# Reordered norms, convolution taps and tails in a 35,000-instruction two-block network on one core

## The diff under test

No product and no byte of weights is added or dropped; what moves is the order, and some work goes from one engine to another.

- **Taps.** `TAPS` now counts single instructions (one tap of one of four tiles). 24 of the 124 stand ahead of the q chunks, on tiles 0 and 1, while the second half of the convolution's input is computed; 9 follow each q chunk (were 12), 7 each k chunk (were 8), 12 each of three v chunks.
- **q and k norms.** The sums of squares come from ScalarE's `Square` with `accum_out`, 16 instructions of 64 columns a chunk; VectorE's `tensor_reduce` is gone.
- **The convolution's norm** (root, inverse, product, SiLU, split) moves into the attention loop; the second column sum is interleaved with the first scores.
- **Modulation of layer 0.** Chunks come in pairs of shift and scale (`ADA_ORDER`), so the first columns of `h` are made before the last chunk; one `w_in` chunk is loaded ahead of the last.
- **Entry of each norm.** A one-column `Sqrt` is issued ahead of the squares; the shifted value is written as the high half directly, and VectorE forms the low half from shift, value and high half.
- **Second block.** A slice of `conv_rest` moves behind two products; the GELU gates read PSUM; the last products of the LRU wait by pairs; `acc_chunks` waits for one pair of tiles at a time in the last down chunks; in the last layer norm the product with the gain comes before the root.

```diff
-TAPS = [[3, 3, 3, 3, 2, 2, 2, 2, 4, 4, 3], [1, 1, 1, 1, 3, 3, 3, 3, 4, 4, 7]]
+TAPS = [[14, 10, 9, 9, 9, 9, 7, 7, 7, 7, 12, 12, 12], [6, 6, 1, 1, 1, 1, 10, 10, 10, 10, 22, 23, 23]]
+ADA_ORDER = [0, 4, 1, 5, 2, 6, 3, 7]
...
# VectorE, convolution input
+                early = (TAPS[l][0] + TAPS[l][1]) // 2
+                tap_order = ([(tap, m) for pair in ((0, 1), (2, 3)) for tap in range(early) for m in pair]
+                             + [(tap, m) for tap in range(early, CONV_K) for m in range(CT)])
...
                 for half in range(2):
...
                     chunk(2)
+                    if half:
+                        conv_taps(0)
+                    next_lo()
+                    if half:
+                        conv_taps(1)
...
# VectorE, q and k chunks
-                    dve.wait_ge(qk_squared, t.next("qk_squared"))
-                    dve.tensor_reduce(small[:, 0:4 * n], qsq[:, 0:n, :].rearrange("p t (g d) -> p (t g) d", d=QK),
-                                             AX.X, ALU.add).then_inc(qk_ssq, t.one("qk_ssq"))
                     dve.wait_ge(qk_root, t.next("qk_root"))
                     recip(small[:, 16:16 + 4 * n])
...
-                    conv_taps(tap, tap + TAPS[l][c])
-                    tap += TAPS[l][c]
+                    conv_taps(2 + c)
...
# ScalarE, q and k chunks
-                    f(qsq[:, 0:n, :], qs[:, c % 2, 0:n, :], ACT.Square).then_inc(qk_squared, t.one("qk_squared"))
+                        for g in range(CC // QK):
+                            r = slice(QK * g, QK * g + QK)
+                            last = f(qsq[:, tt, r], qs[:, c % 2, tt, r], ACT.Square,
+                                     accum_out=small[:, 4 * tt + g:4 * tt + g + 1])
+                    last.then_inc(qk_squared, t.one("qk_squared"))
...
# TensorE, between v and attention
-                column_sums(lambda k: zc[:, k, 0:TX], CT, TX, psum[:, 6, :], "zc_ready")
-                gemm_M(a_bank, hH, hL, 4, lambda: column_sums(
-                    lambda k: zsq[:, k, 0:TX], CT, TX, psum[:, 7, :], "zsq_ready"))
+                gemm_M(d_bank, hH, hL, 4, lambda: column_sums(
+                    lambda k: zc[:, k, 0:TX], CT, TX, psum[:, 6, :], "zc_ready"))
...
+                moved_a()
+                z_square_sum(0)
+                moved_d()
                 scores(0)
+                for k in range(1, CT):
+                    z_square_sum(k)
                 scores(1)
-                moved_a()
-                pe.wait_ge(z_normed, t.next("z_normed", CT))
...
# VectorE, attention loop
+                    if i in z_root_at(segs):
+                        invert_root(z_root_at(segs).index(i))
+                    if i in z_normed_at(segs):
+                        norm_z(z_normed_at(segs).index(i))
+                    if 2 <= i - z_split_at(segs) < CT + 2:
+                        low_z(i - z_split_at(segs) - 2)
...
# ScalarE, entry of each norm
+                    if k == 0:
+                        f(ssq[:, 0:1], eps6, ACT.Sqrt)
                     act.wait_ge(d_free, d0 + k + 1)
                     f(square[:, k, 0:T], xT[:, k, 0:T], ACT.Square).then_inc(square_ready, t.one("square_ready"))
...
-                        last = f(mix[:, k, c], mix[:, k, c], ACT.Identity,
+                        last = f(hH[:, k, c], mix[:, k, c], ACT.Identity,
                                  bias=mods[:, l, 3 * KT * which + k, v:v + 1])
-                    last.then_inc(y_ready, t.one("y_ready"))
-                    split_own(k, T)
+                    last.then_inc(h_hi, t.one("h_hi"))
...
# TensorE, second block
-            for k0 in (0, 2):
+            for k0 in (0, 2, 4):
                 acc_chunks(xcH, xcL, [k0], ready="o_split")
-            acc_chunks(xcH, xcL, [4, 6], final=True, ready="o_split")
+            acc_chunks(xcH, xcL, [6], final=True, ready="o_split")
...
-                ff_tiles()
-                ff_tiles()
-                acc_chunks(ffH2, ffL2, [0, 2], final=True)
+                acc_chunks(ffH2, ffL2, [0, 2], final=True, each=ff_tiles)
...
# VectorE, hybrid mixer
-            conv_rest(8, d_before["cx", 2])
+            conv_rest(8, d_before["cx", 2], [0])
...
+            conv_rest(8, d_before["cx", 2], [1, 2])
```

More of the change, by code:

```diff
@@ L155, in chunk_plan @@
         if l == 0:
-            cols("w_ada", l, 0, ADA_FIRST)
+            for c in ADA_ORDER[:-1]:
+                cols("w_ada", l, c * CC, 1)
+            cols("w_in", l, CONV_W, 1)
+            cols("w_ada", l, ADA_ORDER[-1] * CC, 1)
         for half in range(2):
+            if l or half:
+                cols("w_in", l, CONV_W + half * CC, 1)
             cols("w_in", l, half * CC, 1)
-            cols("w_in", l, CONV_W + half * CC, 1)
         cols("w_in", l, D, 4)
@@ L548, in units_of, with z_root_at, z_normed_at, z_split_at @@
             return [(h, q) for h in range(HEADS) for q in range(2 * segs)]
+        def z_root_at(segs):
+            return [2 + 3 * j for j in range(4)] if segs == 2 else [2, 3]
+        def z_normed_at(segs):
+            return [13 + 2 * m for m in range(CT)] if segs == 2 else [5 + m for m in range(CT)]
+        def z_split_at(segs):
+            return 21 if segs == 2 else 10
         def fills_of(l):
@@ L568, in _ @@
                 sp.dma_start(raw[:, s, :], a["weights"][s]).then_inc(chunk_landed[s], 16)
-            for n in range(RAW, ADA_FIRST):
+            for n in range(RAW, UNROLLED):
+                if n == ADA_FIRST + 2:
+                    sp.dma_start(rows[:, :], a["rows"]).then_inc(rows_loaded, 16)
                 sp.wait_ge(chunk_used, n + 1 - RAW)
                 sp.dma_start(raw[:, n % RAW, :], a["weights"][n]).then_inc(chunk_landed[n % RAW], 16)
-            sp.dma_start(rows[:, :], a["rows"]).then_inc(rows_loaded, 16)
-            with sp.Fori(ADA_FIRST // RAW, CHUNKS // RAW) as j:
+            with sp.Fori(UNROLLED // RAW, CHUNKS // RAW) as j:
                 for s in range(RAW):
@@ L670, in first_gemm @@
                         each(k)
-                low.then_inc(chunk_used, 1)
+                low.then_inc(chunk_used, frees)
                 t.up("g", 2)
@@ L735, in mlp, with modulation @@
                 down(1, each)
-            def modulation(out):
+            def modulation(out, done=chunk_used):
                 n, slot = t.n.get("chunk", 0), t.slot("chunk", RAW)
@@ L745, in modulation @@
                               tile_position=(0, j))
-                last.then_inc(chunk_used, 1)
+                last.then_inc(done, 1)
                 t.up("chunk")
@@ L765, in spread_row @@
                     def spread_row(s):
+                        c, pair = ADA_ORDER[s], s // 2
+                        if s % 2 == 0 and pair == 2:
+                            pe.wait_ge(gains_ready, 1)
                         pe.wait_ge(ada_saved, t.next("ada_saved"))
-                        for n in range(2 * s, 2 * s + 2):
-                            last = mm(psum[:, 4, 2 * n:2 * n + 2], mod_rows[:, n * P:n * P + P], con("pick"),
+                        for n in range(2 * c, 2 * c + 2):
+                            last = mm(psum[:, MOD_BANKS[pair], 2 * n:2 * n + 2], mod_rows[:, n * P:n * P + P], con("pick"),
                                       start=True, stop=True)
-                        return last
+                        if s % 2:
+                            last.then_inc(mods_done, t.one("mods_done"))
                     pe.wait_ge(cond_silu, t.next("cond_silu"))
-                    for s in range(ADA_FIRST):
+                    for s in range(ADA_FIRST - 1):
                         modulation(d_bank()[:, 0:CC])
@@ L781, in _ @@
                             spread_rms(TA)
-                    spread_row(ADA_FIRST - 1).then_inc(mods_done, t.one("mods_done"))
+                    spread_row(ADA_FIRST - 2)
+                    t.up("chunk")
+                    modulation(d_bank()[:, 0:CC], ada_last)
+                    spread_row(ADA_FIRST - 1)
+                    t.up("chunk", -2)
                 for half in range(2):
                     if half == 0:
-                        first_gemm(d_bank, hH, hL, TX)
-                    else:
-                        gemm_T(d_bank, hH, hL, TX)
-                    gemm_T(a_bank, hH, hL, TX)
+                        if l == 0:
+                            pe.wait_ge(gains_ready, 3)
+                        first_gemm(a_bank, hH, hL, TX, frees=2 if l == 0 else 1)
+                        t.up("chunk", 1 if l == 0 else 0)
+                    else:
+                        gemm_T(a_bank, hH, hL, TX)
+                    gemm_T(d_bank, hH, hL, TX)
                 def turn(c, tts):
@@ L922, in residual, with acc_chunks @@
                    start=k % 4 == 0, stop=False)
-            def acc_chunks(H, L, k0s, final=False, ready=None):
-                ws = [[w.rearrange("p (k n) -> p k n", k=2) for w in open_chunk()] for _ in k0s]
+            def acc_chunks(H, L, k0s, final=False, ready=None, each=None):
```

(147 more changed lines are left out.)

211 lines of the change are left out of this document (114 added, 97 removed).

## What the kernel has to compute

```
first_block, 2 layers, for x (and for the context in layer 0):
    sx, ax, gx, ... = split(silu(c) @ w_ada + b_ada, 6)
    h    = rmsnorm(x, norm1_g) * (1 + ax) + sx
    u, q, k, v, gates = split(h @ w_in)
    z    = u[:, :512] * sigmoid(u[:, 512:])
    z    = depthwise_conv(z, 31 taps) + b_dw
    zc   = silu(layernorm(z, conv_ln_g, conv_ln_b))
    attn = softmax differences of rmsnorm(q), rmsnorm(k) with rope, times v, 8 heads
    x   += gx * ((g_conv * (zc @ w_conv_out) + g_attn * (attn @ w_attn_out)) @ w_out)
    x   += gx2 * relu(modulate(rmsnorm(x)) @ w_mlp1)^2 @ w_mlp2
second_block, 2 layers (a hybrid of sliding window and delta rule; an RG-LRU):
    x = layer_norm(alpha * x + mixer(x)); x = layer_norm(alpha * x + relu(x @ w1)^2 @ w2)
    RG-LRU mixer: (scan(conv(x @ w_in_a)) * gelu(x @ w_in_b)) @ w_out
```

## Baseline

| what | us |
|---|---|
| median of three runs (2173.40 to 2175.98) | 2174.09 |
| profiled execution, its own time | 2172.95 |
| its span | 2171.2 |
| TensorE matmuls busy | 2041.7 (94%) |
| VectorE busy | 1403.8 (65%) |
| ScalarE busy | 977.3 (45%) |
| chain of work that ended last: TensorE / VectorE / ScalarE | 76% / 16% / 5% |
| mean granted TensorE clock | 0.97 of full speed |

### Its profile

The page is one execution under the profiler, slowest core; times in us unless marked ns, Lnnn a source line. Parts: engine busy times, 40 slices in busy tenths (PEclk is TensorE's granted clock), DMA queues, the critical chain, the costliest instruction groups (busy, mean ns, idle before and its releaser), DMA issues.

```text
span 2171.2 us, 35612 instructions
## 1 busy us (share of the span) xinstructions
PE 2041.7 (94%) x13834; PEld 1797.3 (83%) x13834; DVE 1403.8 (65%) x2190; ACT 977.3 (45%) x1590; POOL 161.0 (7%) x174
## 2 busy tenths in 40 slices
PE   5998799999899999989989989999999999979998
PEld 4898666888688888879967989999898998878997
DVE  5499798534455555578967667776756455775554
ACT  3334276323523232365356464445824444574442
POOL 0000000000010000000000003223120111000110
PEclk8999999999999999999999999999999999999999
DMA  7222166222122222224246545554202555443553
GB/s 295 98 78 78 59 239 228 97 97 95 61 97 97 97 97 97 97 98 137 78 154 217 186 144 185 183 193 173 104 21 78 177 190 193 158 154 118 191 180 110
DMA packets 40891, 294.51 MB, mean 136 GB/s; under 512 B 4544, under 2 KB 4544, under 8 KB 5456
## 3 DMA queue, kind: packets, MB, share of 16 engines
q1 hardware_dynamic: 40464, 290.73, 37.4%
q0 software_dynamic: 320, 2.26, 0.3%
HBM read 291.93 MB, written 1.05 MB: 135 GB/s over the span
## 4 chain that ended last, share of the span: by engine, by line
PE 76%; DVE 16%; ACT 5%; DMA 2%; issue 1%; POOL 0%; SPq 0%; ACTq 0%; DVEq 0%; POOLq 0%
PE psum L624 17%; PE psum L626 17%; PE psum L625 17%; DVE zc L2068 6%; PE psum L936 3%; PE psum L940 3%; PE psum L937 3%; DVE weights_lo L1845 3%; PE psum L1144 2%; PE psum L744 2%; PE psum L825 2%; PE psum L664 1%; PE psum L847 1%; ACT weights_hi L1281 1%; DMA raw_weights<-in_weights 1%; PE psum L665 1%
## 5 line engine op out<-in xcount | busy, mean ns | idle before, releaser
L1845 DVE TENSOR_TENSOR weights_lo<-raw_weights,weights_hi 128x2048 fp32r<-128x2048 f32 x225 | 512.5, 2290 | 173.1 <-ACT weights_hi L1281 172.7
L1281 ACT ACTIVATE weights_hi<-raw_weights 128x2048 fp32r<-128x2048 f32 x225 | 428.3, 1908 | 156.0 <-DMA raw_weights<-in_weights 149.4
L1916 DVE SCALAR_TENSOR_TENSOR xT<-psum,mods,xT 128x256 f32<-128x256 f32 x408 | 181.0, 479 | 199.5 <-PE psum L626 196.1
L624 PE MATMUL psum<-h_hi,weights_hi 128*128 128x512 f32 (+1 forms) x832 | 280.9, 338 | 0.3 <-ACT ff L1371 0.3
L626 PE MATMUL psum<-h_lo,weights_hi 128*128 128x512 f32 (+1 forms) x832 | 279.2, 336 | 0.0
L625 PE MATMUL psum<-h_hi,weights_lo 128*128 128x512 f32 (+1 forms) x832 | 277.7, 334 | 0.0
L2676 POOL TENSOR_TENSOR ffsq<-ff 128x256 f32<-128x256 f32 (+1 forms) x128 | 118.6, 928 | 1645.4 <-ACT ff L1371 1144.4
L624 PE MATMUL psum<-weights_hi,h_hi 128*128 128x256 f32 x704 | 199.5, 283 | 6.0 <-ACT val L1459 3.2
L625 PE MATMUL psum<-weights_lo,h_hi 128*128 128x256 f32 x704 | 196.5, 279 | 0.0
L626 PE MATMUL psum<-weights_hi,h_lo 128*128 128x256 f32 x704 | 196.3, 279 | 0.0
L624 PE MATMUL psum<-g_hi,weights_hi 128*128 128x256 f32 x688 | 193.5, 281 | 0.0
(11 more groups left out here) (415 smaller groups left out, 4262.2 us busy)
## 6 DMA issues: line engine op xcount, KB each, us to landing
raw_weights<-in_weights SPq DMA_DIRECT2D x273, 1024.0 KB, 4.8
staged_x<-in_x_rows SPq DMA_DIRECT2D x1, 2048.0 KB, 10.3
masks<-in_masks POOLq DMA_DIRECT2D x1, 1152.0 KB, 6.5
ln_rows<-in_ln_rows POOLq DMA_DIRECT2D x1, 1024.0 KB, 7.2
out<-outrow SPq DMA_DIRECT2D x4, 256.0 KB, 2.0
rows<-in_rows SPq DMA_DIRECT2D x1, 584.0 KB, 10.2
consts<-in_consts SPq DMA_DIRECT2D x1, 386.0 KB, 3.3
cols<-in_cols SPq DMA_DIRECT2D x1, 306.0 KB, 2.8
```

The source lines that it names most:

```text
L624: mm(out, *pair(wh, vh), start=i == 0, stop=False)
L1281: f(w_hi[:, s, :], raw[:, s, :], ACT.Copy).then_inc(hi_done, 1)
L1845: tt_(w_lo[:, s, :], raw[:, s, :], w_hi[:, s, :].bitcast(F32), ALU.subtract).then_inc(lo_done, 1)
L1916: last = stt(xT[:, m, c], b[:, c], mods[:, l, which + m, v:v + 1], xT[:, m, c], ALU.mult, ALU.add)
```

## On the chip

Faster: a run takes 2.9% less time than it did.

The changed kernel takes 2113.80 us (median of four runs, 2112.45 to 2114.25); beside it the kernel before took 2175.03 us. The ratio is 0.9714, with a 95% interval of 0.9697 to 0.9731. The profiled execution has a span of 2112.0 us, against 2171.2.

A forecast was written before the change was run, and what follows sets the result against it. TensorE was taken to bound the kernel, except in gaps where it waits for VectorE or ScalarE. Terms of 28, 11, 3, 6, 5, 4 and 2 us sum to 59 of 2174: 2115 us, 2097 to 2137 in 8 of 10 cases.

The forecast's parts named there:

- layer 0 of the first block up to its MLP: Layer 0, first block: 25 us taken off VectorE, plus 8 for the norm, less 5 in attention: 28 us.
- the second block: Second block: recurrent mixer 6 us, hybrid's taps 4, last down chunks and tail 2.
- The largest term: Layer 0 ahead of attention: moving 24 taps takes 16 us off VectorE, dropping eight reductions 9; 25 us counted.
- the gain ends where TensorE has no gap left: Layer 0: VectorE then needs less than TensorE per chunk, so TensorE's own gaps and low clock limit the gain.
- the norm inside attention: Layer 0: the convolution's norm leaves the path to the first softmax, 8 us gained, 5 given back in the loop.
- Layer 1: Layer 1, first block: half as many columns in its taps and smaller gaps; 11 us gained.
- The term of 3 us: Kernel start: pairing the modulation chunks shortens TensorE's wait for the first low halves, read as 19.2 us; perhaps 3 us.
- The recurrent mixer: Second block: the mixer holds most of 15.7 us of TensorE idle time from 1900 to 2000 us; 6 us gained.
- The last down products and the tail: Last down chunks and the kernel's end: 2 us gained.
- The hybrid mixer's taps: Hybrid mixer: its taps give 4 us.
- The entries of the norms: Entries of the norms: 5 us gained.
- The other side: Small squares delay ScalarE's splits and roots, VectorE bounds attention: 104 us lost against 59, 2219 us; slower by over 0.2%: 0.04.

## Looking back

### Why the prediction was right in its sum and where its steps missed

The forecast was 2115 us, 59 us gained, and the kernel takes 2113.8; in the traces the gain is 59.2 us. That the sum came so close is luck in part, for two misses cancel: layer 0 of the first block up to its MLP was to gain 28 us and gained 20.1, and the second block was to gain 12 (mixers, last down products, tail) and gained 21.2.

**The main cause, as forecast.** The largest term was 25 us in layer 0 of the first block, from taking 24 convolution taps of 0.66 us and eight reductions of 1.14 us off VectorE while it was the engine that TensorE waited for. From the first product of the layer to its last v product the time fell by 27.5 us, of which 3.4 is a column sum that moved behind that border. TensorE's idle time in this stage went from 17.1 us to none, and its granted clock from 0.96 to 0.99. With taps and reductions both put back, and all other parts of the change kept, the stage grew by 20.1 us again and the kernel took 2134.0 us instead of 2113.8; against the kernel before the ratio rose from 0.9714 to 0.9828. That is 20 of the 61 us by the medians and 25 of 62 by the ratios. VectorE's load ahead of attention in layer 0 is therefore the main cause, and the largest single piece of the gain. From the first product to the root ahead of layer 0's MLP the kernel before took 533.7 us, the changed one 513.6, and the one with taps and reductions put back 533.8: what else was changed in this stretch cancels, to within the some 2 us by which traces of the same code differ there. Put back one at a time, the taps cost 8.8 us in the stage and the sums 1.2: VectorE had 7.6 us of room between 100 and 200 us, and either change alone mostly disappears into it. The forecast also said that the gain ends where TensorE has no gap left; TensorE has none from 100 to 200 us after.

**The step that failed: the norm inside attention.** The forecast took 8 us for moving the root, inverse, product and SiLU of the convolution's norm off the path to the first softmax, and 5 us given back in the attention loop, 3 us gained net. Measured against the changed kernel with this norm put ahead of attention again, the way from the last v product to the fifth attention unit is 7.6 us shorter (13.7 against 21.3), as forecast, but the loop from the fifth to the last unit is 9.4 us longer (91.6 against 82.2), not 5. Up to the root ahead of the MLP the move pays nothing that shows in layer 0: 326.2 us with the norm ahead, 325.5 to 327.5 in the traces of five kernels with it inside. Two things were missed. First, what stands in the loop: on ScalarE the SiLU brings two table loads of 1.28 us around it, and VectorE, already busy 82 of 88 us there before, gets 6.5 us more (four inverses of 0.94 us and four products of 0.68). How the 9.4 us divide between the two engines is open. Second, the second column sum now comes after the last v chunk, where before it stood inside it; with the norm put back ahead, the way to the fifth unit took 21.3 us against 14.0 in the kernel before. From the last v product to the last attention unit the changed kernel took 9.1 us longer than the kernel before, of which 3.4 is this sum. In layer 1, which has 16 units against 32, the move pays 5 to 6 us: with the norm ahead TensorE waits 6.8 us there for the first exponentials, and its clock in the loop reads 0.92 against 1.00. Against the kernel before, layer 1 from its first scores to the root ahead of its MLP gained 0.9 us only.

**Layer 1: right size, another cause.** The forecast gave it 11 us, argued from half-width taps and the smaller gaps. Its front, from spreading the root at its entry to the first scores, gained 11.7 us, but with taps and sums put back the front lost only 1.1 of them, and with the convolution's norm put back ahead of attention it took 149.4 us, as in the changed kernel. What made the other 10.6 was not isolated. The traces show TensorE's idle time in the front down from 11.6 to 4.5 us: the waits for the first low halves at the layer's entry from 5.2 to 3.6 us, for the column sum from 2.4 to none, and for the rotated q and k from 2.3 to 0.9. The second column sum now stands mostly behind the first scores.

**A row misread.** At the start the forecast reckoned with a wait of 19.2 us for the first low halves. That figure is the total of eight waits over the whole kernel; the one at the start is 8.8 us. The term of 3 us was taken much smaller, and the first product starts 4.0 us earlier.

**Terms that were too small.** The recurrent mixer was put at 6 us and gained 10.5. TensorE's two waits of 6.0 and 5.2 us there are gone, and the clock of the stretch is back from 0.91 to 1.00; in the traces of six more variants with the same code there this stage took 95.6 to 96.9 us, against 106.4 before. No run put this part back alone, so its cause is read from the traces and not shown. The last down products and the tail were put at 2 us and gained 5.6; the 2.46 us wait for the last low tile stands once in each of two MLPs, and putting it back alone lengthened the two by 3.5 us. The hybrid mixer's taps were put at 4, and the stretch that holds them gained 5.1. The entries of the norms were put at 5; the stretch that holds those of layer 0's MLP and layer 1 gained 2.9, the one with the third 0.9. These stretches hold other work too.

**The other side came in small part.** The forecast's way to a slower kernel was ScalarE held back by sixteen small squares a chunk, and each attention unit held up by 1.5 us. The squares cost ScalarE 3.9 us a chunk in layer 0, but it was busy only 39 of 50 us at the most there, and TensorE had no gap. The loop of layer 0 did grow, by 9.4 us over 27 units, which is 0.35 us each; from its first to its last scores the loop of layer 1 took 57.0 us against 56.7.

### What to carry to other kernels

When two engines are nearly level, look at how much room the second has before counting what is taken off the first: here 24 taps were worth 8.8 us alone, eight reductions 1.2, and both together 20.1 in that stage. For the same reason a part that is undone alone and costs nothing has not been shown useless. Moving a serial piece into a loop is only worth what the loop's engines have free, and on ScalarE a function with another table brings its loads along, there and back. When stages of two traces are compared, the work between the two events has to be the same: a piece that moves over a border shows as a gain on one side and a loss on the other.

### What the runs showed of the hardware

An activation with an accumulated sum is two records on ScalarE. After, in the q chunks (start us, us, engine, line, operation):

```profile
91.25 0.24 ACT L1499 ACTIVATE qsq<-qs 128x64 f32<-128x64 f32 x1
91.40 0.19 ACT L1499 ACTIVATION_READ_ACCUMULATOR qsq<-qs 128x1 f32 x1
91.49 0.24 ACT L1499 ACTIVATE qsq<-qs 128x64 f32<-128x64 f32 x1
91.64 0.19 ACT L1499 ACTIVATION_READ_ACCUMULATOR qsq<-qs 128x1 f32 x1
```

One pair every 0.24 us makes 3.9 us for 16, where one Square of the whole chunk took 1.06 us and the reduction on VectorE 1.14. The trade is dear in total and pays only where VectorE is the bound: with the taps back in their old place, the sums on ScalarE were worth 11.2 us up to layer 0's last v product, and 1.2 with the taps moved.

The change of tables for the root inside attention, after:

```profile
237.48 1.28 ACT L1406 ACT_TABLE_LOAD   x1
238.77 0.69 ACT L1406 ACTIVATE root<-psum,consts 128x512 f32<-128x512 f32 x1
239.48 1.28 ACT L1542 ACT_TABLE_LOAD   x1
240.77 0.56 ACT L1542 ACTIVATE exA<-psum,small,qprod 128x256 f32<-128x256 f32 x1
```

Each load takes 1.28 us, and the next activation starts 0.01 us after it. The Trainium skill, in "ScalarE: Activation LUTs", section "What ACT_TABLE_LOAD costs", gives about 1283 ns for the load, and a drain of about 1380 ns for 2.66 us a switch. The load agrees with this trace; the drain does not show here, where two switches and the root between them fit in 3.3 us, and the measurement decides.

TensorE ran at the lower of its two clocks after an idle time of 2.03 us inside attention, in the kernel that leaves out the root and the SiLU there: 16 matmuls took 1.93 us after it, at a granted clock of 0.50 (1.2 GHz), and 1.07 before, at 1.00 (2.4 GHz). The Trainium skill, in "Advanced Engine Details and Errata", section "Clock Domains", says that this array's clock is gated to 1.2 GHz when idle, from 2.4; the granted clock of these rows agrees with those two levels.
